# Attention values with the probabilities as weights, in a two-layer hybrid encoder on eight cores

## The diff under test

The probabilities become the weights: for each key tile, head and 128-query tile one matmul has 128 columns of probabilities as weight and 65 columns passing, 64 of values and one of ones, so that the denominator falls out as column 64 of an accumulator with queries on the partitions. One group uses both banks 4 and 5, each for half of its query tiles (in A: for one key head). VectorE takes the reciprocal of four columns and multiplies into `OTM`. Two steps later, four matmuls with an identity transpose the group into a filler bank, and ScalarE (A and C) or VectorE (B) copies it to `OT`. The filler now uses banks 6 and 7 in turn and no longer skips a step after each projection of stage B. Keys of A and C are kept in two tiles with zeros in the other head's half, so that their score matmuls have 128 rows; GpSimd writes these zeros and the ones.

```diff
 def pair_proj(self, l, stage, s, p):
-        for i in (0, 1):
+        for i in range(3):
...
-                bn = self.bank(7)
+                b, bn = self.open()            # banks 6 and 7 in turn
...
-                yield -1 if stage == "B" else 0
+                self.close(b)
+                yield 2
+                yield 0
...
 t is Score, stage A
-  i = mm(e, PS[base + hh][:, 0:GS], KA[HS[hh], tl(j)], QA[HS[hh], :, tl(it.m)], False, True, True)
+  i = mm(e, PS[base + hh][:, 0:GS], KA[hh][:, tl(j)], QA[:, :, tl(it.m)], False, True, True)
 stage C
-  i = mm(e, PS[base + hh][:, off:off + wd], QK[it.s][2][HS[hh], tl(j)],
-         QK[it.s][0][HS[hh], m0 * 128:m0 * 128 + wd], fresh[hh], True, True)
+  i = mm(e, PS[base + hh][:, off:off + wd], QK[it.s][2 + hh][:, tl(j)],
+         QK[it.s][0][:, m0 * 128:m0 * 128 + wd], fresh[hh], True, True)
 t is Values
-                for (j, off, a, b, first) in it.parts:
-                    for hh in range(2):
-                        pr = PTF[:, pp * 1024 + hh * GS + off:pp * 1024 + hh * GS + off + b - a]
-                        i = mm(e, PS[it.ob][HS[hh], a:b], v[:, HS[hh]], pr, first, False, True)
-                for (j, off, a, b, first) in it.parts:
-                    for hh in range(2):
-                        i = mm(e, PS[6][HS[hh], a:b], onesb[:, 0:64], pr, first, False, True)
+                    for k in range(m1 - m0 + 1):
+                        for hh in range(2):
+                            qt = m0 + k - 4 * it.g
+                            half, a = (hh, k) if it.stage == "A" else (qt // 2, qt % 2 * 2 + hh)
+                            if half not in begun:
+                                bank(4 + half, it.bn[half])
+                            o = pp + hh * GS + off + k * 128
+                            i = mm(e, ACV[half][:, a, 0:65], PTF[:, o:o + 128], v[:, 2 * j + hh, 0:65],
+                                   half not in begun, True, True)
+            elif t is Turn:
+                w.wait_ge("normed", it.gid, 0)
+                w.wait_ge("normed", it.gid, 1)
+                bank(it.bank, it.bn)
+                for c in range(4):
+                    i = mm(e, PS[it.bank][:, c * 128:(c + 1) * 128], OTM[:, it.gid % 2, c * 128:(c + 1) * 128], identb[:, :],
+                           True, True)
 ScalarE
-                    e.activation(out=RD[:, ri, :], in_=PS[6][:, :], func=AF.Ln)
-                    e.activation(out=RD[:, ri, :], in_=RD[:, ri, :], func=AF.Exp, scale=-1.0)
+            elif t is Turn and it.stage != "B":
+                    i = e.activation(out=OT[2][:, it.p, sl(it.g)], in_=PS[it.bank][:, :], func=AF.Copy)
 VectorE, t is Norm
-                    e.tensor_tensor(out=o, in0=i0, in1=i1, op=ALU.mult)
+                e.reciprocal(out=rcp, in_=den)          # den: column 64 of the accumulators; in A the sink is added first
+                w.wait_ge("recip", it.gid, it.half)
+                e.tensor_tensor(out=o, in0=ACV[it.half][:, :, 0:64], in1=rcp.unsqueeze(2).to_broadcast([128, 4, 64]),
+                                op=ALU.mult)
 GpSimd
+            elif t is ZeroA:
+                e.memset(KA[0][HS[1], :], 0.0)
+                e.memset(KA[1][HS[0], :], 0.0)
+                e.memset(VA[:, :, 64:65], 1.0)
```

More of the change, by code:

```diff
@@ L51 @@
 ZeroSet = namedtuple("ZeroSet", "n s after")
+ZeroA = namedtuple("ZeroA", "l after")
+ZeroC = namedtuple("ZeroC", "l n s")
 Aug = namedtuple("Aug", "l n s p")
@@ L58 @@
 Score = namedtuple("Score", "sid stage l p n s g m w parts base bn0 bn1")
-Values = namedtuple("Values", "sid stage l p n s g m parts ob obn dbn")
-Norm = namedtuple("Norm", "gid stage l p g m ob obn db dbn sid part")
+Values = namedtuple("Values", "sid stage l p n s g m parts gid first bn ends")
+Norm = namedtuple("Norm", "gid stage l half bn")
+Turn = namedtuple("Turn", "gid stage l p g m bank bn")
 Gate = namedtuple("Gate", "l dc g k u yb ybn gb gbn tn a0 a1")
@@ L84, in __init__ @@
         self.pool_norms = set()
+        self.open_bank = None
+        self.closed = {6: 0, 7: 0}
+        self.clock = 0
     def put(self, it):
@@ L115, in ada @@
     def ada(self, l, jb, bank=None, n=1):
-        b = 5 + self.turn("pj", 3) if bank is None else bank
         us = [self.unit("wada", l * 24 + jb + i, 2048, i > 0) for i in range(n)]
-        self.put(Ada(l, jb, tuple(us), b, self.bank(b)))
+        if bank is None:
+            b = 5 + self.turn("pj", 3)
+            bank = (b, self.bank(b))
+        self.put(Ada(l, jb, tuple(us), *bank))
     def squares(self, which, l, g, on="pool"):
@@ L160, in a_group, with open, close @@
                 then()
+    def open(self):
+        b = min((b for b in (6, 7) if b != self.open_bank), key=lambda b: self.closed[b])
+        self.open_bank = b
+        return b, self.bank(b)
+    def close(self, b):
+        self.clock += 1
+        self.closed[b] = self.clock
+        self.open_bank = None
     def pair_proj(self, l, stage, s, p):
         base = l * 30 + (6 if stage == "B" else 18) + p * 3
-        for i in (0, 1):
+        for i in range(3):
             u = self.unit("win", base + i, 1024)
@@ L168, in pair_proj @@
                 key = (l, stage, p, i, g)
-                bn = self.bank(7)
+                b, bn = self.open()
                 for h in range(4):
-                    self.put(ProjF(key, u, g, h, 7, bn))
+                    self.put(ProjF(key, u, g, h, b, bn) if i < 2 else ProjV(key, u, g, h, b, bn))
                     if h < 3:
                         yield 2
-                self.put(Keep(key, l, stage, s, p, i, g, 7, bn))
+                self.put(Keep(key, l, stage, s, p, i, g, b, bn))
+                self.close(b)
                 yield 2
-                yield -1 if stage == "B" else 0
[L177 to L187, removed]
+                yield 0
     def forget(self, l):
         u = self.unit("wf", l, 256)
-        bn = self.bank(7)
+        b, bn = self.open()
         for h in range(4):
-            self.put(Forget(l, u, h, 7, bn))
+            self.put(Forget(l, u, h, b, bn))
             yield 2
-        self.put(LogF(l, 7, bn))
+        self.put(LogF(l, b, bn))
+        self.close(b)
         yield 0
@@ L224, in pair_filler @@
             self.put(Bias(l, i + 1, 1 - s, p))
+            if p < 2:
+                self.put(ZeroC(l, i + 1, 1 - s))
         if l == 0 and i < 4:
             for k in range(2):
-                self.ada(l, 8 + 4 * i + 2 * k, 7, 2)
+                b, bn = self.open()
+                self.ada(l, 8 + 4 * i + 2 * k, (b, bn), 2)
+                self.close(b)
                 yield 5
@@ L240, in values @@
             return
-        v, fin = self.held
+        v = self.held
         self.held = None
         self.put(v)
-        if fin is not None:
-            self.put(fin(0))
-            self.pend.append([fin(1), fin(2)])
+        for half in v.ends:
+            self.put(Norm(v.gid, v.stage, v.l, half, v.bn[half]))
+        if 1 in v.ends:
+            self.pend.append([False, True, v])
     def settle(self):
@@ L250, in settle @@
         for f in self.pend:
-            self.put(f.pop(0))
-            if f:
+            if f.pop(0):
+                v = f[0]
+                kept = self.open_bank
+                b, bn = self.open()
+                self.put(Turn(v.gid, v.stage, v.l, v.p, v.g, v.m, b, bn))
+                self.close(b)
+                self.open_bank = kept
+            else:
                 keep.append(f)
@@ L265, in run_steps @@
         for i in range(n):
-            score, values, fin = steps[i]
+            score, values = steps[i]
             self.put(score)
@@ L282, in run_steps @@
             self.values()
-            self.held = (values, fin)
+            self.held = values
         if filler is not None:
@@ L297, in step, with group @@
         return sid, base, self.bank(base), self.bank(base + 1)
+    def group(self):
+        self.gid += 1
+        return self.gid - 1, (self.bank(4), self.bank(5))
     def a_steps(self, l):
@@ L301, in a_steps @@
         for m in range(NT):
-            ob = 4 + self.turn("ob", 2)
-            obn = self.bank(ob)
-            dbn = self.bank(6)
+            gid, bn = self.group()
             js = [m] if m == 0 else [m - 1, m]
@@ L307, in a_steps @@
                 sid, *banks = self.step()
-                fin = self.group_end("A", l, 0, 0, m, ob, obn, dbn, sid) if j == m else None
-                steps.append((Score(sid, "A", l, 0, 0, 0, m // 4, m, GS, ((j, 0, 0, GS),), *banks),
-                              Values(sid, "A", l, 0, 0, 0, m // 4, m, ((j, 0, 0, GS, j == js[0]),), ob, obn, dbn), fin))
+                steps.append((Score(sid, "A", l, 0, 0, 0, m // 4, m, GS, ((j, 0, 0, 0),), *banks),
+                              Values(sid, "A", l, 0, 0, 0, m // 4, m, ((j, 0, 0, 3),), gid, j == js[0], bn,
+                                     (0, 1) if j == m else ())))
                 self.a_last = sid
@@ L318, in pair_steps @@
```

(139 more changed lines are left out.)

35 lines of the change are left out of this document (removed).

## The program it belongs to

```python
# D_MODEL 1024, SEQ 2048, DEPTH 2, 8 heads of 64 in each attention
proj = einsum('bsd,de->bse', h, w_in)
qa, ka, va, qb, kb, vb, fb, qc, kc, vc, gates = split(proj, ...)
o_a = sliding_window_sink_attention(qa, ka, va, sinks)    # 2 key heads; own chunk of 64 + 2 before; sink in the denominator
o_b = forgetting_attention(qb, kb, vb, fb + b_forget)     # causal over all keys, decay added to the scores
o_c = chunked_relpos_attention(qc, kc, vc, rel_table)     # own chunk + 8 before, relative bias
# each: probs = softmax(scores + bias);  out = einsum('hqs,shd->qhd', probs.astype(bf16), v)
y = einsum('bskw,kwd->bskd', stack([o_a, o_b, o_c]), w_branch)
merged = sum_k sigmoid(gates_k) * y_k
```

## The kernel as it stood

| | before |
|---|---|
| median of 3 runs | 2722.88 us (2721.32 to 2723.8) |
| profiled execution, its own time | 2722.36 us |
| span of its slowest core (core 6) | 2720.8 us |
| spans of the 8 cores | 2715.5 to 2720.8 us |
| mean granted TensorE clock, by core | 0.989 to 0.996 |
| PE busy | 2616.9 us (96%), 16192 matmuls |
| ACT busy | 982.8 us (36%) |
| DVE busy | 956.8 us (35%) |
| POOL busy | 276.1 us (10%) |
| chain that ended last | PE 91%, DMA 3%, ACT 2%, DVE 2% |

### Profiler output for the unedited kernel

One profiled execution on the slowest core, in us unless ns is written; L12 is line 12 of the kernel. 1 busy time (PEld: TensorE's weight loads), 2 busy tenths in 40 slices (PEclk: granted clock), 3 DMA queues, 4 the chain that ended last, 5 costly groups with the idle time before them and its releaser, 6 DMA issues.

```text
span 2720.8 us, 42448 instructions; the slowest of 8 cores (2715.5 to 2720.8 us)
## 1 busy us (share of the span) xinstructions
PE 2616.9 (96%) x16192; PEld 1199.2 (44%) x16192; DVE 956.8 (35%) x1423; ACT 982.8 (36%) x1326; POOL 276.1 (10%) x338
## 2 busy tenths in 40 slices
PE   3899999999999999999989999999999999999998
PEld 1434444554444444444433344455444444444443
DVE  2552222224445423232264322122344462232326
ACT  2466665562223410101244666655422243101012
POOL 2410000000001200000130100000000020000002
PEclk8999999999999999999999999999999999999999
DMA  9204321212225353433331001021122243222223
GB/s 211 46 16 74 50 36 21 61 19 35 36 36 140 50 90 55 70 63 63 86 110 29 16 14 21 17 56 30 24 36 35 41 117 62 39 39 39 40 31 124
DMA packets 66516, 148.09 MB, mean 54 GB/s; under 512 B 6592, under 2 KB 19456, under 8 KB 64272
## 3 DMA queue, kind: packets, MB, share of 16 engines
q0 software_dynamic: 55712, 99.76, 23.9%
q1 hardware_dynamic: 10608, 45.61, 4.8%
HBM read 228.12 MB, written 16.97 MB: 90 GB/s over the span
## 4 chain that ended last, share of the span: by engine, by line
PE 91%; DMA 3%; ACT 2%; DVE 2%; issue 2%; POOL 0%; DVEq 0%; ACTq 0%; POOLq 0%
PE ps L654 72%; PE ps L653 19%; DMA sb_WS<-wada 1%; DMA sb_WS<-win 1%; ACT sb_PT L885 1%; ACT sb_HT L863 0%; DVE sb_TMPF L958 0%; DVE sb_XT L949 0%; DVE sb_RD L1033 0%; DVE sb_XT L1082 0%; DVE sb_W L977 0%; DMA sb_WS<-wfi 0%; POOL sb_W L1118 0%; DVE sb_W L979 0%; ACT sb_TMPF L844 0%
## 5 line engine op out<-in xcount | busy, mean ns | idle before, releaser
L654 PE MATMUL ps<-sb_HT,sb_WS 128*128 128x512 bf16 (+1 forms) x5760 | 1310.6, 381 | 28.8 <-DMA sb_WS<-win 11.2
L654 PEld LDWEIGHTS ps<-sb_HT,sb_WS 128*128 128x128 bf16 (+1 forms) x5760 | 550.8, 98 | 700.9 <-issue 66.9
L885 ACT ACTIVATE sb_PT<-ps 128x1024 bf16<-128x1024 f32 x454 | 464.5, 1024 | 367.9 <-PE ps L653 363.7
L654 PE MATMUL ps<-sb_W,sb_WS 128*128 128x512 bf16 x1920 | 418.0, 379 | 0.6 <-DVE sb_W L1089 0.6
L916 ACT ACTIVATE sb_TMPF<-ps 128x512 f32<-128x512 f32 x176 | 104.8, 598 | 693.3 <-PE ps L654 693.3
L1089 DVE TENSOR_TENSOR sb_W<-ps,sb_TMPF 128x512 bf16<-128x512 f32 x176 | 121.4, 692 | 481.8 <-PE ps L654 469.0
L654 PEld LDWEIGHTS ps<-sb_W,sb_WS 128*128 128x128 bf16 x1920 | 187.5, 98 | 226.7 <-issue 1.6
L653 PE MATMUL ps<-sb_W 128*128 128x512 bf16 (+7 forms) x1212 | 256.1, 337 | 0.0
L910 ACT ACTIVATE sb_TMPF<-ps 128x512 f32<-128x512 f32 x192 | 114.8, 598 | 376.0 <-PE ps L654 372.6
L1082 DVE SCALAR_TENSOR_TENSOR sb_XT<-ps,sb_modT,sb_XT 128x512 f32<-128x512 f32 x256 | 186.5, 749 | 154.1 <-PE ps L654 153.5
L653 PE MATMUL ps<-sb_PT,sb_W 128*64 128x512 bf16 (+3 forms) x1212 | 197.0, 351 | 11.0 <-ACT sb_PT L885 8.9
(11 more groups left out here) (67 smaller groups left out, 1376.0 us busy)
## 6 DMA issues: line engine op xcount, KB each, us to landing
sb_WS<-wada POOLq DMA_DIRECT2D x48, 512.0 KB, 9.1
sb_WS<-wfi POOLq DMA_DIRECT2D x44, 512.0 KB, 6.6
sb_WS<-wmg POOLq DMA_DIRECT2D x48, 384.0 KB, 5.1
sb_XT<-x SPq DMA_DIRECT2D x8, 2048.0 KB, 18.7
sb_WS<-win POOLq DMA_DIRECT2D x60, 256.0 KB, 4.5
sb_WS<-wfo POOLq DMA_DIRECT2D x24, 512.0 KB, 6.1
xs<-sb_XT SPq DMA_DIRECT2D x4, 2048.0 KB, 6.4
sb_XT<-xs SPq DMA_DIRECT2D x4, 2048.0 KB, 17.9
```

The source lines that it names most:

```text
L654: return e.matmul(o, lhsT=l_, rhs=r_, start=st, stop=sp)
L885: i = e.activation(out=PTF[:, pp * 1024:(pp + 1) * 1024], in_=PSA[:, base * GS:(base + 2) * GS], func=AF.Exp)
```

## On the chip

Change in run time: -3.3%.

The changed kernel takes 2632.07 us (2631.45 to 2632.35) against 2723.34 us on the same chip: 91 us less, a ratio of 0.967 with a 95% interval of 0.965 to 0.969. The forecast was 2600 us, in a range of 2555 to 2660.

A forecast was written before the change was run, and what follows sets the result against it. TensorE was taken to bound attention: 308 us removed, 137 and 23 added, net 148; 13 for the last pairs and 12 for division waits given back, leaving about 123 us saved. Forecast 2600 us, range 2555 to 2660.

The forecast's parts named there:

- the 0.65 us: Attention's full steps: TensorE time removed with the old value and ones matmuls, shape changes included; 308 us over 474 steps.
- the price of the waits: Between attention groups: the next group waits for VectorE's division, 96 groups at 0.1 to 0.15 us, 12 us given back.
- the value matmuls: Attention on TensorE: 3,792 added matmuls with new 128-column weights and 65 columns passing, 0.036 us each, 137 us.
- The last pair of each layer: End of each layer's attention: without projections it follows the exponentials; 36 steps keep about 0.36 us each, 13 us.
- Rows: Scores of A and C: pairs stop running side by side (0.21 to 0.43 us), two shape changes go, so nothing.
- The other side: Value matmuls: loads don't hide behind 65 columns, 326 us with transposes, about 2790 us in all; chance of slower 0.07.

## Review

### Why the forecast held, and where it was off

**Main cause.** The attention of this kernel is bound by TensorE, and the change makes a full step (512 queries of two heads against one key tile) cheaper there. Its values and denominators cost 0.25 us in the timeline after. The timeline before shows 0.24 for the values, 0.31 up to the next scores for the ones, and about 0.1 more on entering the 64-column shape. The 474 full-width steps, 308 us by these distances, become 3,792 matmuls of 0.031 us, 118 us, and 384 transposing matmuls, 23 us: 167 us less TensorE work, where the forecast had 148. With the division left out, which frees TensorE from every wait for it, the changed kernel took 2559 us, 164 us under the kernel before: the saving is there. The program shows 91 us of it, since the division, mostly by the waits for it, cost 73.

**What the 0.65 us was made of.** In the kernel before with nearly all ones matmuls left out, the values and the way out to the next scores took 0.34 us and the entry 0.13 more. So of a step's 0.65 us the values are 0.24, the ones 0.21 and the two changes of shape about 0.2: 114, 100 and 95 us over the 474 steps. That the values no longer change the array's shape is as large a part as the denominators; it follows from the timelines, and no run took it away alone. The new order of the projections and their two banks were not tested alone either. They had little to give in stage B, where TensorE was busy for 494.8 of 504.4 us before.

**Denominators.** That they ride along in the 65th column is a large part. Split off into matmuls of their own they cost 68 us more, and the time went back to 2700 us; in the kernel before, leaving out nearly all ones matmuls saved 64 us, 0.21 us a step less the waits for exponentials that appeared.

**The step that failed: the price of the waits.** The forecast said that the next group would wait for VectorE's division for 0.1 to 0.15 us per group, 12 us in all. The trace after shows 61.7 us of idle for it, and leaving the division out saved 73 us, 0.76 us per group: 32 us in A, 18 in B, 21 in C. A queue of one engine and a buffer were not laid side by side: both accumulator banks belong to one group, VectorE needs about 0.9 us for each half in A (sink, reciprocal, product, and the gaps between them) and it may have begun a 1.41 us copy of projected keys. Queueing the division ahead of the copy brought 18 us (2614 us). The other 55 us stay; in stage A the division is longer than the work between two groups even with nothing ahead of it. How much of them another pair of banks would give back was not tried.

**The waits also cost clock.** The sum had no term for this. On the profiled core of the changed kernel the granted clock fell to half, from 2.4 to 1.2 GHz, six times within attention and the starts of the merges, 20 us in all, which is worth up to 10 us. Each time TensorE had stood idle for the division, 1.8 to 3.8 us in all, within a few us before. In the kernel before, and in the changed kernel without the division, it stood at half for 3.4 us there, worth up to 1.7. One such place, in stage A:

```profile
148.11 0.19 PE L673 MATMUL ps<-sb_W,sb_PT 128*128 128x65 bf16 x1 [1.33 <-DVE sb_RCP L1062]
148.99 0.38 PE L673 MATMUL ps<-sb_W,sb_PT 128*128 128x65 bf16 x7 [0.69 <-DVE sb_OTM L1072]
149.20 1.02 PE L673 MATMUL ps<-sb_alibi,sb_identb 128*128 128x512 bf16 x2
...
153.08 0.59 PE L673 MATMUL ps<-sb_alibi,sb_identb 128*128 128x512 bf16 x2
```

Two bias matmuls of the same size take 1.02 us at 149.20 and 0.59 at 153.08. From 149.30 to 152.60 the granted clock is 0.50. So the 73 us can exceed the idle shown by up to 8.5 us for the clock alone. Not every wait of that length was followed by a lower clock: with the division queued first, TensorE waited 1.76 us ahead of layer 0's merge and the merge began at full clock.

**Luck.** The forecast of 2600 us was 32 us low. It had 61 us too little for the division; 19 us too much for the value matmuls, a part of the sum that has nothing to do with the waits, covered about a third of that.

**A is no faster, for this reason.** With the division left out A takes 126 us in place of 153; with it 157, so the waits and the lower clock after them eat all that its matmuls save.

**Sizes.** A value matmul was taken at 0.036 us and takes 0.031: 19 us to the good. "TensorE: Matmul & The Clock Gate" of the Trainium skill, section "LDWEIGHTS (loading the stationary operand)", gives the time of a load as its columns over 1.2, about 107 ns for 128 columns. The loads' records here last 97 ns each, yet a new one starts every 31 ns, so that duration is not the price in a stream. "TensorEngine Tiling (Array Packing)" of the Trainium skill, section "Instruction Overhead", says that a matmul costs some 60 cycles however few columns pass, 25 ns as an estimate at 2.4 GHz; the traces agree roughly, with 28 ns for a load and one column, and 22 ns of busy time for each added pass of one column.

**The last pair of each layer** has no projections and was to save nothing, 13 us over both layers, because it follows the exponentials. That held: from its first exponential to the merge it takes 25.9 us, 24.7 before, while each of the other pairs of C became 2 to 4 us shorter. Without the division it takes 22.6, so 2.1 of the 6.5 us per layer come free. The other two thirds stay even so, which fits the pace of the exponentials (18.0 us of busy time in it); the division takes the rest.

**Rows.** That padding the scores of A and C to 128 rows gives and takes the same was right to within some 6 us: back on 64 rows the kernel took 2636.6 us against 2632.1, at a clock that was at half for about 20 us more.

**The other side.** The slow case, loads that do not hide behind 65 columns (0.086 us each), did not occur: the price was 0.031. Of the 0.086, 0.026 for the 65 columns is in none of the forecast's rows; the 0.215 us of 512 columns would give 0.027.

### What to carry to other kernels

Where values are narrow (64 columns), probabilities as weights with a column of ones cost one pass for both product and denominator, and put the division on a few numbers per partition. Price the new accumulator's release with its consumer's whole queue: what stands ahead on that engine, both halves in turn, against the work that the producer has between two groups. A saving on the bound engine is only worth what such a release lets through: here 91 of 164 us. Look at the granted clock behind such waits too.

### What the runs showed of the hardware

A stream of loads of 128x128 weights, each with 65 columns passing, ran at 31 ns a pair, and a second load of the same weights with one column added 22 ns. Changing the array's shape cost about 0.1 us each way (0.10 to 0.13 in the timelines), about as much as two heads side by side on 64 rows save on 512 columns: taking the padding back moved the time by 4.5 us, with up to 10 us of the comparison in the clock.

TensorE's granted clock fell to half (1.2 of 2.4 GHz) shortly after idle times of 1.8 to 3.8 us, six times in attention and the merges' starts of the profiled core. At the start of the merge in layer 0, after 1.75 us of idle, the first twelve matmuls took 4.27 us, where they took 2.60 in the kernel before.

The division cost more than the idle time shown, 73 us against 61.7. The clock accounts for up to 8.5 us of that. The idle is also counted from the shown end of a matmul, which holds latency: 193 ns shown against 31 ns between starts, 12 us over 77 waits as an estimate. How the rest divides was not traced.
